# Attention of two mixers over tokens split by parity, in pairs of heads

### Which function is being tuned?

```python
DILATION_GROUPS = ((128, 1), (512, 4), (2048, 16))
for g, (window, dilation) in enumerate(DILATION_GROUPS):
    tab = rel_bias[:, g * HEADS_PER_GROUP:(g + 1) * HEADS_PER_GROUP]
    # query t attends to keys t, t-d, ..., t-window
    o_g, lse_g = _dilated_window_attention(q[:, :, g], k[:, :, g], v[:, :, g], tab, window, dilation)
    outs.append(o_g)
    lses.append(lse_g)
alpha = jax.nn.softmax(jnp.stack(lses, axis=0), axis=0)
o = jnp.sum(alpha[..., None] * jnp.stack(outs, axis=0), axis=0)
```

### What does the change do?

The tokens lie in order of parity: tile 0 holds the even tokens and tile 1 the odd ones, from the load of x to the norm ahead of the last mixer. For the groups of dilation 4 and 16 a query tile then sees only the 128 keys of its own tile; the group of dilation 1 sees 256. A step becomes a pair: two heads and one token tile, eight pairs a layer, with four blocks of 128 keys a head. TensorE does the attention in two places a chunk: in the middle of the first unit and ahead of the third. Logits, weights and turned weights of a pair have one buffer each. The convolution reads its neighbours across the two tiles. The last mixer's norm writes its columns back in order of time, and x and that mixer's values are put in order by way of memory.

TensorE:

```diff
+            def pair_logits(l, n):
+                c, e = divmod(n, 2)
+                if n:
+                    pe.wait_ge(sc_free, (l * PAIRS + n) * 2)
+                own = slice(e * P, (e + 1) * P)
+                for g in range(3):
+                    for i in range(2):
+                        r, o = slice(i * HD, (i + 1) * HD), SC[:, i * 4 * P:(i + 1) * 4 * P]
+                        q = q1[r, 4 * g + c, own]
+                        if g == 0:
+                            m = MM(o.rearrange("p (b z k) -> p b z k", b=2, z=2)[:, :, 1 - e, :], q,
+                                   k1[r, c, :].rearrange("p (b k) -> p b k", b=2), start=True, stop=True, skip_group_check=True)
+                        else:
+                            z = (2 * g - 2 + e) * P
+                            m = MM(o[:, z:z + P], q, k1[r, 4 * g + c, own], start=True, stop=True, skip_group_check=True)
+                m.then_inc(sc_done, 1)
+
+            def pair_turn(l, n):
+                pe.wait_ge(nm_done, l * PAIRS + n + 1)
+                if n:
+                    pe.wait_ge(pt_done, l * PAIRS + n)
+                for b in range(8):
+                    for e in range(2):
+                        r = slice(e * HD, (e + 1) * HD)
+                        m = nc.tensor.transpose(PT1[:, b, e], S1[r, b * P:(b + 1) * P], ident[r, r])
+                m.then_inc(t_done, 1)
+
+            def pair_attend(l, n):
+                c, e = divmod(n, 2)
+                pe.wait_ge(pt_done, l * PAIRS + n + 1)
+                if e == 0 and c:
+                    pe.wait_ge(ol_done, l * 4 + c)
+                for j, (g, kb) in enumerate(BLOCKS[e]):
+                    for i in range(2):
+                        v0 = g * 512 + (2 * c + i) * HD
+                        m = MM(OB[i * HD:(i + 1) * HD, e * P:(e + 1) * P], v1[:, kb, v0:v0 + HD],
+                               pT1[:, (4 * i + j) * P:(4 * i + j + 1) * P], start=j == 0, stop=j == 3, skip_group_check=True)
+                m.then_inc(av_done, 1)
...
                 for j in range(4):
                     c = b + 18 + 3 * j
                     for u in range(3):
                         arrive(c + u)
+                        if u == 2:
+                            pair_logits(l, 2 * j + 1)
+                            pair_turn(l, 2 * j)
+                            if j:
+                                pair_attend(l, 2 * j - 1)
                         half(c + u, prod[u], 0, nh, nl)
                         if u == 0:
-                            if j:
-                                turn_weights(1, st0, 4 * j - 1)
-                            logits_pair(st0, 4 * j)
-                        elif u == 1:
-                            turn_weights(1, st0, 4 * j)
-                            logits(1, st0, 4 * j + 2)
-                        else:
-                            attend1(st0, l, 2 * j)
-                            turn_weights(1, st0, 4 * j + 2)
+                            pair_logits(l, 2 * j)
+                            if j:
+                                pair_turn(l, 2 * j - 1)
+                                pair_attend(l, 2 * j - 2)
                         half(c + u, prod[u], 1, nh, nl).then_inc(unit_done, 1)
-                        if u == 0:
-                            if j:
-                                attend1(st0, l, 2 * j - 1)
-                        elif u == 1:
-                            turn_weights(1, st0, 4 * j + 1)
-                            logits(1, st0, 4 * j + 3)
...
+                def last_turn(k, o):
+                    arrive(k)
+                    half(k, o, 0, nh, nl)
+                    pair_turn(l, 7)
+                    pair_attend(l, 6)
+                    half(k, o, 1, nh, nl).then_inc(unit_done, 1)
+
+                def last_attend(k, o):
+                    arrive(k)
+                    half(k, o, 0, nh, nl)
+                    pair_attend(l, 7)
+                    half(k, o, 1, nh, nl).then_inc(unit_done, 1)
```

VectorE (one pair and the order of a chunk):

```diff
+            def pair_logits(l, n):
+                c, e = divmod(n, 2)
+                dve.wait_ge(sc_done, l * PAIRS + n + 1)
+                if n:
+                    dve.wait_ge(t_done, l * PAIRS + n)
+                for i in range(2):
+                    if e == 0:
+                        dve.wait_ge(b_full[i], (l * 4 + c + 1) * 16)
+                    h = slice(i * 4 * P, (i + 1) * 4 * P)
+                    V.scalar_tensor_tensor(
+                        S1[:, h].rearrange("p (b k) -> p b k", b=4), SC[:, h].rearrange("p (b k) -> p b k", b=4), HD ** -0.5,
+                        B1[:, i, (1 - e) * P:(5 - e) * P].rearrange("p (b k) -> p b k", b=4)[:, :, ::-1], ALU.mult, ALU.add)\
                         .then_inc(sc_free, 1)
+                dve.drain()
+                V.reduce_max(negm[:, n % 4, :], S1[:, :].rearrange("p (i k) -> p i k", i=2), AX, negate=True)\
+                    .then_inc(lg_done, 1)
+
+            def pair_normalise(l, n):
+                dve.wait_ge(ex_done, l * PAIRS + n + 1)
+                V.reciprocal(rinv[:, :], ssum[:, n % 4, :])
+                dve.drain()
+                for i in range(2):
+                    L = S1[:, i * 4 * P:(i + 1) * 4 * P]
+                    v_ = V.tensor_scalar(L, L, rinv[:, i:i + 1], None, ALU.mult)
+                v_.then_inc(nm_done, 1)
...
                 for j in range(4):
                     c = b + 18 + 3 * j
+                    pair_logits(l, 2 * j)
+                    if j:
+                        conv(j - 1, (2,))
+                    pair_normalise(l, 2 * j)
+                    if j:
+                        conv_low(j - 1)
+                    split(c + 3)
+                    pair_logits(l, 2 * j + 1)
+                    split(c + 4)
+                    pair_normalise(l, 2 * j + 1)
+                    if j:
+                        chunk_low(l * 4 + j - 1, j - 1, oH1, oL1)
                     after(c + 2)
                     dve.wait_ge(cv_act, (l * 4 + j + 1) * 2)
...
+                    dve.drain()
+                    conv(j, (0, 1))
                     split(c + 5)
```

GpSimd's queue, in the last mixer, and the order of the columns:

```diff
+        def in_order(v, Aq, t):
+
+            return v[..., t::2] if Aq == 7 else v[..., t * P:(t + 1) * P]
...
+                if h == 1:
+                    gp.wait_ge(v2_done, 1)
+                    gp.dma_start(scr_v.rearrange("(p e) f -> p e f", e=2), m322[:, :].rearrange("p (e f) -> p e f", e=2))\
+                        .then_inc(v2_out, 16)
+                    gp.wait_ge(v2_out, 16)
+                    gp.dma_start(v2[:, :, :], scr_v.rearrange("(t p) f -> p t f", t=2)).then_inc(v2_in, 16)
+            gp.wait_ge(x_done, x_ready(6, 1, 1))
+            gp.wait_ge(std_done, STAT[("n", 7, 1)] + 1)
+            gp.wait_ge(xn_done, 28)
+            gp.dma_start(scr_x.rearrange("(p e) d -> p e d", e=2), x[:, :, :]).then_inc(rows_out, 16)
+            gp.wait_ge(rows_out, 16)
+            gp.dma_start(x[:, :, :], scr_x.rearrange("(t p) d -> p t d", t=2)).then_inc(rows_in, 16)
...
-            act.dma_start(x[:, :, :], a["x"].rearrange("b (t p) d -> (b p) t d", p=P)).then_inc(x_in, 16)
+            act.dma_start(x[:, :, :], a["x"].rearrange("b (p e) d -> (b p) e d", e=2)).then_inc(x_in, 16)
```

More of the change, by code:

```diff
@@ L55 @@
 NORMS = len(STAGES)
-STEPS = 16
+PAIRS = 8
+AT2 = 2 * PAIRS
 SPREAD = ("c", "q", "g", "c", "q", "g", "c", "q", "g", "c", "ga", "g", "gc", "ga")
@@ L124, with width @@
 SLOT, PREV, RAW_FULL = slot_tables()
[L127 to L143, removed]
+BLOCKS = (((1, 0), (0, 0), (2, 0), (0, 1)), ((0, 0), (1, 1), (0, 1), (2, 1)))
+def width(s):
+    return (1 + s % 2) * P
 def chunk_of(hu):
@@ L262, in build @@
         f3 = sb("f3", [P, 512])
-        cpad = sb("cpad", [P, 2, T + 4])
+        cpad = sb("cpad", [P, 2, T + 8])
         oH1 = sb("oH1", [P, 4, T], F32R)
-        with ExitStack() as r:
-            oL1 = sb("oL1", [P, 4, T], F32R, r)
-        pT_more = sb("pT_more", [P, 4 * T])
+        oL1 = sb("oL1", [P, 4, T], F32R)
         ident = sb("ident", [P, P])
@@ L292, in build @@
         with ExitStack() as r:
+            B1 = sb("B1", [P, 2, 5 * P], F32, r)
+            pT1 = sb("pT1", [P, 8 * P], F32, r)
+            S1 = sb("S1", [P, 8 * P], F32, r)
+        with ExitStack() as r:
             w3 = sb("w3", [P, 2, 2048], F32R, r)
@@ L507, in build, with parts @@
         BANK1, BANK2 = tail_banks(TAIL1, True), tail_banks(TAIL2, False)
[L511 to L516, removed]
+        def parts(s):
             hp = s // 2
@@ L942, in exps @@
[L942 to L952, removed]
+                    act.wait_ge(av_done, 16 + s - 1)
@@ new lines, in weights_out, with exps, pair_weights_out @@
+                A(weights_t(s, 0, nb), PT[:, 0:nb * P], ACT.Copy).then_inc(pt_done, 1)
+            def exps(s):
+                act.wait_ge(lg_done, AT2 + s + 1)
+                for e in range(2):
+                    i = A(logits2(s)[:, e, :], logits2(s)[:, e, :], ACT.Exp,
```

(126 more changed lines are left out.)

233 lines of the change are left out of this document (79 added, 154 removed).

### What did one profiled run look like?

How to read it: one execution, slowest core, us unless ns; L and a number is a source line. 1 busy time by engine, 2 the same in 40 slices (tenths; PEclk the granted TensorE clock), 3 DMA queues, 4 the chain that set the end, 5 groups by cost and what they waited for, 6 DMA issues and landing times.

```text
span 2038.2 us, 28922 instructions
## 1 busy us (share of the span) xinstructions
PE 2009.3 (99%) x11661; PEld 1730.9 (85%) x11661; DVE 1437.0 (71%) x1824; ACT 1017.1 (50%) x1282; POOL 37.0 (2%) x78
## 2 busy tenths in 40 slices
PE   7999999999999999999999999999999899999998
PEld 7788788999888878888899998887888798998887
DVE  5887788778787677767887876555645579756554
ACT  4444544544644464445455446445644657646443
POOL 0000000000000000000000000000000000000000
PEclk9999999999999999999999999999999999999999
DMA  9787698649687758758865676554755444566552
GB/s 327 255 281 246 205 300 255 158 153 315 198 282 248 258 180 292 244 193 276 288 191 165 221 255 224 189 185 149 223 186 187 151 141 133 185 202 200 186 186 83
DMA packets 355929, 438.04 MB, mean 215 GB/s; under 512 B 9571, under 2 KB 323371, under 8 KB 355796
## 3 DMA queue, kind: packets, MB, share of 16 engines
q1 hardware_dynamic: 350592, 420.51, 63.2%
q0 software_dynamic: 4160, 14.23, 3.2%
q10 hardware_dynamic: 1044, 1.46, 0.2%
HBM read 435.05 MB, written 1.11 MB: 214 GB/s over the span
## 4 chain that ended last, share of the span: by engine, by line
PE 93%; DVE 2%; ACT 2%; DVEq 1%; DMA 1%; issue 0%; SPq 0%; ACTq 0%
PE PC L1869 7%; PE PC L1871 7%; PE PA L1869 7%; PE PC L1870 7%; PE PA L1871 7%; PE PA L1870 7%; PE PB L1869 6%; PE PB L1871 6%; PE PB L1870 6%; PE PA L1862 5%; PE PA L1863 4%; PE PA L1864 4%; PE PC L1900 3%; PE PC L1862 2%; PE PC L1864 2%; PE PC L1863 2%
## 5 line engine op out<-in xcount | busy, mean ns | idle before, releaser
L1228 DVE TENSOR_TENSOR lo<-raw,hi 128x2048 fp32r<-128x2048 f32 x274 | 626.6, 2288 | 216.3 <-ACT hi L733 215.4
L733 ACT ACTIVATE hi<-raw 128x2048 fp32r<-128x2048 f32 x277 | 529.5, 1912 | 252.5 <-PE PC L1871 109.1
L1254 DVE SCALAR_TENSOR_TENSOR acc<-raw,cs,acc 128x256 f32<-128x256 f32 x448 | 217.0, 484 | 34.9 <-issue 1.3
L1869 PE MATMUL PA<-hi,nn 128*128 128x512 f32 (+1 forms) x528 | 209.7, 397 | 6.7 <-DVE nn L1336 5.6
L1862 PE MATMUL PA<-nn,hi 128*128 128x256 f32 x720 | 209.0, 290 | 2.2 <-ACT q L1130 1.3
L1871 PE MATMUL PA<-hi,nn 128*128 128x512 f32 (+1 forms) x528 | 205.2, 389 | 0.0
L1870 PE MATMUL PA<-lo,nn 128*128 128x512 f32 (+1 forms) x528 | 204.9, 388 | 0.0
L1863 PE MATMUL PA<-nn,lo 128*128 128x256 f32 x720 | 203.6, 283 | 0.0
L1864 PE MATMUL PA<-nn,hi 128*128 128x256 f32 x720 | 203.4, 282 | 0.0
L1869 PE MATMUL PB<-hi,nn 128*128 128x512 f32 x400 | 157.4, 394 | 0.5 <-DVE nn L1336 0.5
L1871 PE MATMUL PB<-hi,nn 128*128 128x512 f32 x400 | 155.9, 390 | 0.0
(11 more groups left out here) (326 smaller groups left out, 3970.4 us busy)
## 6 DMA issues: line engine op xcount, KB each, us to landing
raw<-in_w_in SPq DMA_DIRECT2D x90, 1024.0 KB, 5.9
raw<-in_ada_w SPq DMA_DIRECT2D x66, 1024.0 KB, 6.5
raw<-in_ffn_w_gate SPq DMA_DIRECT2D x88, 512.0 KB, 4.1
raw<-in_ffn_w_up SPq DMA_DIRECT2D x88, 512.0 KB, 5.7
raw<-in_ffn_w_down SPq DMA_DIRECT2D x44, 1024.0 KB, 5.2
raw<-in_ffn_w SPq DMA_DIRECT2D x88, 512.0 KB, 4.8
raw<-in_ffn_w SPq DMA_DIRECT2D x22, 1024.0 KB, 4.8
raw<-in_w_o SPq DMA_DIRECT2D x12, 1024.0 KB, 6.8
```

The lines of the kernel that those rows point to most:

```text
L733: A(paired(n, parts_of(n)[0]), raw_of(n), ACT.Copy).then_inc(hi_done, 1)
L1228: V.tensor_tensor(paired(n, l), raw_of(n), paired(n, h.bitcast(F32)), ALU.subtract).then_inc(lo_done, 1)
L1254: i = V.scalar_tensor_tensor(o, w[:, k, :], cs[:, k:k + 1], o, ALU.mult, ALU.add)
L1869: MM(o, xl, wh[:, c0:c0 + w], start=first, stop=False, skip_group_check=True)
```

### How long did it take before?

| what | before |
|---|---|
| median of 3 executions | 2039.67 us (2039.53 to 2041.19) |
| span of the profiled execution | 2038.2 us |
| PE busy | 2009.3 us (99%) |
| DVE busy | 1437.0 us (71%) |
| ACT busy | 1017.1 us (50%) |
| share of PE in the chain that ended last | 93% |
| window 366 to 385 us (in the first mixer's chunks): PE, DVE, ACT busy | 19.00, 15.67, 10.52 us |
| granted TensorE clock there | 1.00 |

### What was expected?

TensorE was taken to bound the first mixers' attention. Savings of 11.4 us in full chunks and 4.9 in first chunks, less 1.4 in tails, gave about 15 us: 2025.5 us, between 2020 and 2033.

### Did it help?

Change in run time: +2.2%.

The changed kernel takes 2086.81 us (2083.25 to 2089.53), the kernel before beside it 2040.43 us. The ratio is 1.0225, 95% interval 1.021 to 1.0239.

What follows compares the result with a forecast made beforehand.

Steps and rivals of the forecast that it cites:

- The sum: TensorE's attention work: 11.4 us saved in six full chunks, 4.9 in first chunks, 1.4 lost in tails: about 15 us.
- no wait of TensorE shows in either first mixer's attention: First two mixers' attention: TensorE, busy all 19 us from 366 to 385 us, never waits, so its queue's saving reaches the end.
- The rival I named: At every turn TensorE waits for the single-buffered softmax, 2 us for each of 16 pairs, ending about 2057 us; slower: 0.05.
- The estimate that 9.7 us are enough for a pair's softmax: Between a pair's logits and turn: about 9.7 us of projections and logits cover VectorE and ScalarE's estimated 6 to 7 us.
- A place of attention: Two a chunk after the change: logits 0.92, turn 0.65, values 1.03, slower first projection 0.2, together 2.8 us each.
- the full chunk's 1.9 us: Each of six full chunks: attention falls from 7.5 to 5.6 us, saving 1.9 us, 11.4 in all.
- the passage of x and the values through memory: Last mixer: reordering tokens through memory runs beside some 20 us of projections and should be hidden.

### Why was the prediction wrong?

The prediction was 2025.5 us, 15 us faster, and the kernel took 2086.8 us, 46 us slower.

**The main cause: the bias loads, 53.6 us.** The change also gives the bias tables in memory another form. A load, one head's table, was three 1024-byte pieces a partition, 12288 bytes apart, and became five 512-byte pieces, 8192 bytes apart. The median landing went from 7.1 to 14.0 us. With one unused line inserted, so that the pieces lie 9216 bytes apart and nothing else differs, it was 4.8 us and the kernel took 2033.2 us: 53.6 us less than the change as made, and 7 us less than the kernel before. The number of pieces, their size, the bytes and the order of release are the same in that kernel, so none of them brings the loss by itself. Two more runs agree: the kernel before with six 512-byte pieces a partition, 4608 bytes apart, instead of three of 1024 took 2041.35 us against 2040.67; the change with its 320 KB load as one 2560-byte run a partition took 2032.7 us.

**How a late table reaches the end.** In a chunk, two loads start together when the second pair's logits have been read, about 9 us ahead of the next pair's need (issued at 362.5, wanted at 371.9 us). With landings of up to 18.7 us VectorE waited 50.3 us in twelve waits, and TensorE, next in the chain, 4.8 us for the logits' bank and 16.9 us for the weights that it transposes (the turn). The kernel before had issued the first of the two tables 13.6 us ahead (351.98, used at 365.55 us). The later release costs nothing by itself, since with landings of 4.8 us VectorE waits for no bias; how much the slow landing would have cost with the old release was not tried. At the head of each mixer the two first loads hold the DMA engines: at the first one, in 25 us, GpSimd's queue took 52.8% of their time instead of 20.9%, and the weights' queue moved 2.33 MB instead of 5.41. ScalarE waited 14.0 us for one weight unit (13.9 us at the second mixer's head), and the first logits came 8.2 and 7.5 us later in the two layers. With pieces 9216 bytes apart the weights' queue moved 5.58 MB in the same 25 us, and ScalarE did not wait for a weight there. With the tables loaded once a layer the kernel took 2048.06 us: 38.8 us were the chunks, and the remaining 14.9 us are these two heads.

**Part of the wait is paid twice, by the clock.** TensorE's granted clock was 1.00 all through these chunks in the kernel before (340 to 440 us); in the changed one it is lower in the stretches with these waits. The stretches of the changed kernel around the second chunk (us, length, then busy time and instructions of PE, PEld, DVE, ACT, POOL, then granted clock, DMA share, GB/s):

```profile
362.00:382.00 20.00, 19.40 (x183) 18.78 (x181) 10.65 (x16) 5.40 (x8) 1.74 (x2) 1.00 0.87 159
382.00:392.00 10.00, 6.74 (x64) 6.13 (x65) 8.21 (x13) 7.64 (x10) 0.51 (x1) 0.83 0.20 68
...
412.00:422.00 10.00, 7.33 (x60) 6.74 (x58) 8.33 (x12) 8.09 (x11) 1.74 (x2) 0.66 0.29 100
```

TensorE stood idle for part of the two later stretches, and their mean clock is 0.83 and 0.66, so a part of each ran at 1.2 instead of 2.4 GHz. A turn and its value product took 2.95 us from the turn's start to the next projection (386.41 to 389.36 us), against 1.51 us (386.34 to 387.85) where the loads are mended. Over the kernel, against the one with pieces 9216 bytes apart and the same instructions, TensorE was busy 2019.9 instead of 2003.9 us, 16.0 us more, and idle 61.5 instead of 27.4 us, 34.1 us more: together the 50.1 us between the two spans. The added idle time is nearly all waits: 16.9 us at the turn and 4.8 us for the logits' bank in the chunks, 9.8 us for a split weight unit at the two heads. That the extra busy time is the clock's is read from these rows; no run changed the clock alone.

**The step that failed.** The sum counted only TensorE's own work and said that "no wait of TensorE shows in either first mixer's attention", so what its queue loses the end should gain. That was true of the kernel before. The sum carried it over to the changed kernel and put the loads of the bias tables, in the same diff, at nothing: neither their landing against the new release nor the DMA time that they take from the weights was in it. In the changed kernel the landing had a median of 14.0 us, TensorE's idle time grew by 34.1 us, and the loads' spacing alone was worth 53.6 us. The range of 2020 to 2033 us had no room for it.

**The rival I named had the right place and the wrong reason.** It let TensorE wait at the turns for the single-buffered softmax, to 2057 us. TensorE did wait there, 16.9 us, but with the tables loaded once a layer these waits are gone, while each buffer is as single as in the change. The estimate that 9.7 us are enough for a pair's softmax held.

**What the sum got right.** A place of attention, one of the two in a chunk where TensorE does logits, turn and values, was put at 2.8 us. With the pieces 12288 bytes apart (2033.56 us) the chain shows one, from its logits to the first projection after it:

```profile
385.26 0.63 PE PC L2103 x4
385.89 0.45 PE PC L2107 x8
386.34 0.49 PE PB L2118 x16
386.83 1.02 PE PC L2130 x16
387.85 0.31 PE PA L1876
```

That is 0.63 + 0.45 for logits (0.92 predicted), 0.49 for the turn (0.65), 1.02 for the values (1.03) and 0.19 above the usual 0.12 us for the first projection (0.2): 2.78 us. The chunk's period there is 22.84 us (362.42 to 385.26), against 24.72 us before (363.87 to 388.59): 1.88 us saved, 1.9 predicted. Over the whole kernel the span fell from 2038.2 to 2030.7 us, 7.5 us; with the 7.6 us that the next paragraph explains it is 15.1, where 15 were predicted. Of the sum's terms only the full chunk's 1.9 us was read singly, and executions of either kernel differ by nearly 2 us, so that the total meets the forecast so closely is in part luck.

**What the sum still missed with the loads mended.** Then 7.1 us are gained, not 15. Of the missing 8 us, about 7.6 are slower matmuls, a term that the sum did not have, nearly all in stages whose work the change leaves as it was. cpad grew by 32 bytes a partition and moved what lies behind it, the fourth weight buffer and the mixer's output among it. Matmuls with one operand moved and the other not became longer, 395 instead of 389 ns for most; with both moved they stayed at 390 ns. From start to start those out of the moved weight buffer take 271.8 instead of 265.4 us, and those of the mixer's output with the other weight buffers 48.0 instead of 46.8 us. Moving everything behind cpad by another 32 bytes brought 4.0 us of the first back; that the kernel's time fell with it (2030.97 against 2033.56 us) is likely and not proven. From the last mixer's first logits to the end it is 403.7 instead of 402.2 us, and these matmuls account for the 1.5 us, so nothing there is left for the passage of x and the values through memory, which the prediction held to be hidden; no run took that passage out.

### What carries over to other kernels?

A bound engine's saving is the change's gain only if every other stream in the diff keeps its place: list each load whose form, release or time of need is changed, and set its landing against the time that is left. When a small load lands late, try another distance between its pieces in memory, which was what counted here and not their size, and look at what it takes from the other queues while it runs, also far from its user. And after a change of allocations compare matmul durations in untouched stages: a shift of some buffers by 32 bytes went here with 7.6 us, half of what the change was to save.

### What did the runs show of the hardware that I had not expected?

- Landing of a bias load from GpSimd's queue went with the distance between a partition's pieces in memory. Pieces of 512 bytes took 4.4 us at 4608 bytes apart, 4.8 at 9216, 8.2 at 12288 and 14.0 at 8192; one contiguous run took 4.9 us. Neither bytes (320 KB, at 4608 bytes 384 KB) nor the number of pieces (five, there six) follows this order. The two slow distances are multiples of 4096 bytes and the two fast ones are not, but four distances make no rule, and why 8192 bytes is the worst is not shown by any run.
- The Trainium skill, "DMA: Bandwidth & Descriptors", section "Latency and other measured facts", reports for the sync and scalar queues lower transfer rates where the rows of the partitions lie a large power of two apart in memory, from 512 KiB on, and the full rate again with 4 MiB padded by 4 KiB. These runs show a like effect between the pieces of one partition, on GpSimd's queue, at a distance of 8 KiB, where 1 KiB of padding was enough: 14.0 to 4.8 us. Whether the cause is the same no run shows.
- Two loads of 320 KB held back the weights of another queue: while GpSimd's queue took 52.8% of the 16 DMA engines' time in 25 us, the weights' queue had 26.2% and moved 2.33 MB, and ScalarE waited 14.0 us for a weight unit; at 15.0% for the same loads it had 66.6% and moved 5.58 MB.
- A matmul's duration changed with the place of its two operands in SBUF relative to each other. With one of them 32 bytes further on and the other at its old place, 128x512 matmuls took a median of 394 to 396 ns instead of 389; with both moved by 32 bytes they stayed at 389. With 64 bytes in place of 32 it was 388 ns for one of the three passes out of the moved weight buffer and 392 to 394 ns for the two others. Why is not shown by any run.
